# Neighbourhood attention: key and query tiles of 8 rows by 16 columns, and one exponential for two adjacent score banks

**Profile.** One profiled execution on the slowest core, in us unless ns is written; L12 is line 12 of the kernel. 1 busy time (PEld: TensorE's weight loads), 2 busy tenths in 40 slices (PEclk: granted clock), 3 DMA queues, 4 the chain that ended last, 5 costly groups with the idle time before them and its releaser, 6 DMA issues.

```text
span 1126.1 us, 18412 instructions; the slowest of 8 cores (1124.4 to 1126.1 us)
## 1 busy us (share of the span) xinstructions
PE 1076.0 (96%) x5755; PEld 532.5 (47%) x5866; DVE 583.1 (52%) x1003; ACT 540.7 (48%) x969; POOL 39.6 (4%) x56
## 2 busy tenths in 40 slices
PE   3899989999997999999999999999999999999998
PEld 2445456666544544444444444444444444444443
DVE  3577867777666544444444464616070707070707
ACT  3588879888697322222222346151606060606060
POOL 0000010000230000000000000000000000000000
PEclk9999999999999999999999999999999999999999
DMA  8685631351292942222100740040404040404007
GB/s 264 206 209 187 180 76 35 62 97 34 40 197 61 193 69 38 38 38 38 22 17 1 224 75 1 1 75 1 76 1 75 1 75 1 75 1 76 1 1 299
DMA packets 28284, 89.01 MB, mean 79 GB/s; under 512 B 2592, under 2 KB 15008, under 8 KB 21920
## 3 DMA queue, kind: packets, MB, share of 16 engines
q0 software_dynamic: 7072, 36.96, 20.1%
q1 hardware_dynamic: 21120, 50.86, 14.6%
HBM read 110.10 MB, written 12.58 MB: 109 GB/s over the span
## 4 chain that ended last, share of the span: by engine, by line
PE 85%; ACT 5%; issue 4%; DVE 3%; DMA 1%; ACTq 0%; SPq 0%; DVEq 0%
PE ps L804 20%; PE ps L816 20%; PE ps L740 15%; PE ps L754 5%; PE ps L781 5%; PE ps L551 4%; PE ps L577 3%; PE ps L517 3%; PE ps L751 2%; PE ps L512 2%; PE ps L590 1%; PE ps L608 1%; DMA arena<-w_qkv 1%; ACT arena L946 1%; PE ps L460 1%
## 5 line engine op out<-in xcount | busy, mean ns | idle before, releaser
L1255 DVE TENSOR_TENSOR arena<-ps,arena 128x512 f32<-128x512 f32 x256 | 176.6, 691 | 255.9 <-PE ps L816 224.3
L804 PE MATMUL ps<-arena 128*128 128x512 bf16 x1004 | 221.6, 379 | 1.1
L816 PE MATMUL ps<-arena 128*128 128x512 bf16 x1003 | 221.2, 379 | 1.1
L1012 ACT ACTIVATE arena<-ps 128x512 f32<-128x512 f32 x128 | 76.3, 596 | 242.6 <-PE ps L804 242.2
L740 PE MATMUL ps<-arena 128*128 128x512 bf16 x752 | 179.9, 379 | 0.8
L816 PEld LDWEIGHTS ps<-arena 128*128 128x128 bf16 x1024 | 100.4, 98 | 120.7
L804 PEld LDWEIGHTS ps<-arena 128*128 128x128 bf16 x1024 | 100.0, 98 | 121.0
L978 ACT ACTIVATE arena<-ps,vec 128x512 f32<-128x512 f32 x96 | 66.0, 687 | 179.5 <-PE ps L740 179.5
L1220 DVE TENSOR_TENSOR arena<-arena,ps 128x512 f32<-128x512 f32 x96 | 66.0, 688 | 130.5 <-PE ps L754 93.2
L740 PEld LDWEIGHTS ps<-arena 128*128 128x128 bf16 x768 | 75.1, 98 | 90.4
L921 ACT ACTIVATE arena<-ps 128x512 bf16<-128x512 f32 (+1 forms) x184 | 86.4, 557 | 6.2 <-PE ps L577 5.5
(11 more groups left out here) (121 smaller groups left out, 968.1 us busy)
## 6 DMA issues: line engine op xcount, KB each, us to landing
arena<-xT SPq DMA_DIRECT2D x22, 1024.0 KB, 10.2
arena<-w_ff POOLq DMA_DIRECT2D x16, 1024.0 KB, 13.2
arena<-w_gate POOLq DMA_DIRECT2D x8, 1024.0 KB, 10.8
y<-arena SPq DMA_DIRECT2D x15, 512.0 KB, 2.9
arena<-w_qkv SPq DMA_DIRECT2D x6, 1024.0 KB, 15.1
xscratch<-arena SPq DMA_DIRECT2D x64, 64.0 KB, 2.1
arena<-xscratch SPq DMA_DIRECT2D x2, 2048.0 KB, 27.7
arena<-nabias POOLq DMA_DIRECT2D x4, 832.0 KB, 9.0
```

Source lines behind the costliest of these rows:

```text
L804: ins = e.matmul(ff_bank(g)[:], lhsT=w1s[s][:, k, fc * 128:(fc + 1) * 128], rhs=h2T[:, k, tb * 512:(tb + 1) * 512], start=(k == 0), stop=( ...
L816: ins = e.matmul(ff_bank(g)[:], lhsT=w2s[s][:, fc, d * 128:(d + 1) * 128], rhs=aTs[s][:, fc, tb * 512:(tb + 1) * 512], start=(fc == 0), st ...
L1012: e.activation(out=t, in_=ff_bank(48 * grp + i)[:], func=AF.Relu).then_inc(a_rl, 1)
L1255: e.tensor_tensor(out=x1[tb][:, d, :], in0=ff_bank(g)[:], in1=x1[tb][:, d, :], op=ALU.add).then_inc(v_f2, 1)
```

**Starting point.**

| What | Value |
| --- | --- |
| Median time before | 1128.85 us |
| Time of the profiled execution | 1127.65 us |
| Span of its slowest core | 1126.1 us |
| TensorE busy | 1076.0 us (96%) |
| VectorE busy | 583.1 us (52%) |
| ScalarE busy | 540.7 us (48%) |
| GpSimd busy | 39.6 us (4%) |
| Chain that ended last, by engine | PE 85%, ACT 5%, issue 4%, DVE 3% |

**Reference program.**

```python
def neighbourhood_attention_2d(q, k, v, rpb):      # 8 heads x 64
    r = jnp.arange(rows); rs = jnp.clip(r - wr // 2, 0, rows - wr)
    c = jnp.arange(GRID_W); cs = jnp.clip(c - NA_WIN_COLS // 2, 0, GRID_W - NA_WIN_COLS)
    ...
    s = jnp.einsum('brchd,brwkhd->bhrcwk', qg, kb).astype(jnp.float32) * scale
    s = s + bias[None].astype(jnp.float32)
    s = jnp.where(col_valid[:, None, :], s, NEG_INF)
    p = jax.nn.softmax(s, axis=(-2, -1)).astype(v.dtype)
    o = jnp.einsum('bhrcwk,brwkhd->brchd', p, vb)
...
# layer: x + (sig(g_na)*y_na + sig(g_f)*y_f + sig(g_mem)*y_mem) @ w_out, then x + relu(RMSNorm(x) @ w_ff1)^2 @ w_ff2
```

**Change tried.** Tokens are stored in another order, in which a tile of 128 keys or queries covers 8 rows by 16 columns instead of 2 rows by 64 columns. A unit then needs 3, 4 or 5 key tiles: per pair of heads 3, 3, 5, 5 for the four edge tiles and 4 for the other twelve. The key tiles are read with a stride of two elements. The query tiles, which interleave other parts of the token order, are gathered by GpSimd with 22 small copies for each head (before: one copy for each head on VectorE). The bias table, 26 blocks of 128 columns for each pair of heads, becomes 32 blocks for the edge tiles and 24 for the others, and the exponentials of both are taken on ScalarE. PSUM is one tensor, so that one exponential covers two adjacent banks. The copy to `oT` becomes two copies of 64 columns. The query projections of the last token block come earlier, and the DFT table is loaded later. The column DFT's results are copied in three pieces for each bank instead of two.

```diff
+def stored_tokens():
+
+    pos = np.arange(4096)
+    j, i = pos // 32, pos % 32
+    side = np.where(j < 64, j // 8 % 2, j // 4 % 2)
+    row = np.where(j < 64, j // 16 * 8 + j % 8, j // 8 * 4 + j % 4)
+    return row, np.array(OCT)[side, i // 16, i % 2] + i % 16 // 2
...
+def key_tiles(tl):
+
+    if tl < 4:
+        first = 0 if tl < 2 else 12
+        return [first + c for c in ((3, 0, 1), (1, 2, 3))[tl % 2]] + ([16, 17] if tl >= 2 else [])
+    rb, s = (tl - 4) // 4, tl % 4
+    return [4 * b + c for b in (rb, rb + 1) for c in ((s - 1) % 4, s)]
+
+
+def first_chunk(tl):
+
+    return (0, 3, 6, 11)[tl] if tl < 4 else (0, 4, 8, 4)[tl % 4]
+
+
+def tile_parts(tl):
+
+    if tl < 4:
+        return [(0 if tl < 2 else 7, 2 * (tl % 2) + n) for n in range(2)]
+    rb, s = (tl - 4) // 4, tl % 4
+    return [(2 * rb + 1, s), (2 * rb + 2, s)]
...
-         + _mixed(_K2[:2], _Q2[:2], _vt(12, 2)) + _mixed(_K2[2:], _Q2[2:]) + _mixed(_Q3[:2], _K3[:2], _vt(14, 2))
-         + _mixed(_Q3[2:], _K3[2:], [("k", 4, 0), ("k", 4, 2)]) + _vt(16, 2))
+         + _mixed(_K2[:2], _Q2[:2], _vt(12, 2)) + _mixed(_K2[2:], _Q2[2:]) + _Q3 + _mixed(_K3[:2], _K3[2:], _vt(14, 2))
+         + [("k", 4, 0), ("k", 4, 2)] + _vt(16, 2))
...
+def exp_groups(n):
+
+    cnt, first = SB[n + 1] - SB[n], SB[n] % 4
+    if first == 3:
+        return [(0, 1), (1, cnt - 1)]
+    return [(0, 2)] + [(2, 1)] * (cnt - 2)
...
-        ps = [st.enter_context(nc.psum_tensor("ps%d" % i, [128, 512], F32)) for i in range(8)]
-        psb = [p[:].bitcast(BF16) for p in ps]
+        psum = st.enter_context(nc.psum_tensor("psum", [128, 4096], F32))
+
+        ps = [psum[:, 512 * i:512 * i + 512] for i in (0, 1, 2, 7, 4, 5, 6, 3)]
+        psb = [p.bitcast(BF16) for p in ps]
...
-        nab = [reg(o, 3328).rearrange("p (c q) -> p c q", c=26) for o in (W0 + 26624, W0 + 15616)]
+        nabe = reg(W0 + 26624, 4096).rearrange("p (c q) -> p c q", c=2 * NE)
+        nabi = [reg(o, 3072).rearrange("p (c q) -> p c q", c=2 * NI) for o in (W0 + 14592, W0 + 38912)]
...
+        def tile_of(tokens, f):
+
+            return tokens[:, 256 * (f // 2) + f % 2:256 * (f // 2) + 256:2]
+
+        def own_part(base, grp, s):
+
+            o = base + 512 * (grp // 2) + 128 * (grp % 2)
+            if s % 2:
+                o += 128 * (s - 1)
+                return oTf[:, o:o + 128].rearrange("p (r x) -> p r x", r=4)[:, :, 16:32]
+            o, step = o + s // 2, 257 - s
+            return oTf[:, o:o + 2 * step].rearrange("p (h z) -> p h z", h=2)[:, :, 0:128].rearrange("p h (r x) -> p h r x", r=4)[:, :, :, 0:16:2]
...
-            e.wait_ge(p_it, len(ITEMS))
-            e.dma_start(out=ftab, in_=tab_d).then_inc(d_tab, 16)
...
+            e.wait_ge(v_pm, 64)
+            e.dma_start(out=ftab, in_=tab_d).then_inc(d_tab, 16)
...
+            def copy_queries(hp, hh):
+
+                pr = (H0, H1)[hh]
+
+                src = QT[pr, hp, :].rearrange("p (b h f r x) -> p b h f r x", b=4, h=2, f=2, r=4)
+                dst = qzz[hp % 2][pr, :, hh, :]
+                for edge in range(2):
+
+                    rows, tile = src[:, 3 * edge, :, edge, :, :], dst[:, 2 * edge:2 * edge + 2, :]
+                    e.tensor_copy(out=tile[:, :, 64:128].rearrange("p h (r x) -> p h r x", r=4), in_=rows[:, :, :, 16:32])
+                    for t in range(2):
+                        for h in range(2):
+                            par = (t + h) % 2
+                            e.tensor_copy(out=tile[:, t, 32 * h:32 * h + 32].rearrange("p (r x) -> p r x", r=4), in_=rows[:, h, :, par:16:2])
+                inner = dst[:, 4:16, :].rearrange("p (b s) q -> p b s q", s=4)
+                for half in range(2):
+                    rows, to = src[:, half:half + 3, :, 1 - half, :, :], inner[:, :, :, 64 * half:64 * half + 64]
+                    for h in range(2):
+                        ins = e.tensor_copy(out=to[:, :, 2 * h + 1, :].rearrange("p b (r x) -> p b r x", r=4), in_=rows[:, :, h, :, 16:32])
+                    for t in range(2):
+                        for h in range(2):
+                            par = (t + h) % 2
+                            ins = e.tensor_copy(out=to[:, :, 2 * t, 32 * h:32 * h + 32].rearrange("p b (r x) -> p b r x", r=4), in_=rows[:, :, h, :, par:16:2])
+                ins.then_inc(g_qc, 1)
...
-            e.dma_start(out=nab[0], in_=nab_d[0]).then_inc(d_nab[0], 16)
+            e.dma_start(out=nabe, in_=nabe_d[0]).then_inc(d_nabe, 16)
             e.wait_ge(p_it, LAST_Q + 1)
             e.memset(qzf[0].bitcast(F32), 0.0).then_inc(g_qz, 1)
+            e.wait_ge(g_qz, 1)
+            e.wait_ge(v_it, LAST_Q + 1)
+            copy_queries(0, 0)
+            e.wait_ge(p_ss, NBLK)
+            e.dma_start(out=nabi[0], in_=nabi_d[0]).then_inc(d_nabi[0], 16)
+            copy_queries(0, 1)
             e.wait_ge(p_it, len(ITEMS))
+            e.dma_start(out=nabi[1], in_=nabi_d[1]).then_inc(d_nabi[1], 16)
+            e.wait_ge(g_qc, 2)
             e.memset(qzf[1].bitcast(F32), 0.0).then_inc(g_qz, 1)
+            e.wait_ge(g_qz, 2)
             for hp in range(1, 4):
-                if hp == 1:
-                    e.wait_ge(v_it, len(ITEMS))
-                    e.wait_ge(v_h, 8 * NBLK)
-                else:
-                    e.wait_ge(v_pm, 16 * (hp - 1))
-                e.dma_start(out=nab[hp % 2], in_=nab_d[hp]).then_inc(d_nab[hp % 2], 16)
-            e.wait_ge(v_qz, 8)
+                e.wait_ge(v_pm, 16 * (hp - 1) + 4)
+                e.dma_start(out=nabe, in_=nabe_d[hp]).then_inc(d_nabe, 16)
+                if hp >= 2:
+                    e.wait_ge(p_s, SB[16 * (hp - 1)])
+                copy_queries(hp, 0)
+                copy_queries(hp, 1)
+                if hp < 3:
+                    e.wait_ge(v_pm, 16 * hp)
+                    e.dma_start(out=nabi[(hp + 1) % 2], in_=nabi_d[hp + 1]).then_inc(d_nabi[(hp + 1) % 2], 16)
+            e.wait_ge(g_qc, 8)
...
             def scores(n):
                 hp, tl = n // 16, n % 16
-                b0, nb, voff = na_band(tl)
+                tiles = key_tiles(tl)
                 if tl == 0:
-                    e.wait_ge(v_qz, 2 * hp + 2)
-                for j in range(nb):
+                    e.wait_ge(g_qc, 2 * hp + 2)
+                for j, f in enumerate(tiles):
                     use = SB[n] + j // 2
                     if j % 2 == 0 and use >= 4:
                         e.wait_ge(a_e, use - 3)
-                    f = b0 + j
-                    ins = e.matmul(ps[SCORE_BANKS[use % 4]][:, (j % 2) * 256:(j % 2) * 256 + 256], lhsT=KT[:, hp, f * 128:(f + 1) * 128],
+                    ins = e.matmul(ps[SCORE_BANKS[use % 4]][:, (j % 2) * 256:(j % 2) * 256 + 256], lhsT=tile_of(KT[:, hp, :], f),
                                    rhs=qzz[hp % 2][:, tl].rearrange("p h q -> p (h q)"), start=True, stop=True)
-                    if j % 2 == 1 or j == nb - 1:
+                    if j % 2 == 1 or j == len(tiles) - 1:
                         ins.then_inc(p_s, 1)
...
+            def bias_exp_edge(hp, piece):
+                if piece == 0:
+                    e.wait_ge(d_nabe, 16 * (hp + 1))
+                c = slice(8 * piece, 8 * piece + 8)
+                e.activation(out=nabe[:, c, :], in_=nabe[:, c, :], func=AF.Exp).then_inc(a_nabe, 1)
+
             def bias_exp(hp, piece):
                 if piece == 0:
-                    e.wait_ge(d_nab[hp % 2], 16 * (hp // 2 + 1))
-                c = slice(*((0, 7), (7, 14), (14, 20), (20, 26))[piece])
-                e.activation(out=nab[hp % 2][:, c, :], in_=nab[hp % 2][:, c, :], func=AF.Exp).then_inc(a_nab, 1)
+                    e.wait_ge(d_nabi[hp % 2], 16 * (hp // 2 + 1))
+                c = slice(8 * piece, 8 * piece + 8)
+                e.activation(out=nabi[hp % 2][:, c, :], in_=nabi[hp % 2][:, c, :], func=AF.Exp).then_inc(a_nabi, 1)
...
-                    e.activation(out=oT[:, hp, tl * 128:(tl + 1) * 128], in_=psb[OUT_BANKS[par]][:, 512:640], func=AF.Copy).then_inc(a_ot, 1)
+                    for half, (grp, c) in enumerate(tile_parts(tl)):
+                        dst = own_part(2048 * hp, grp, c)
+                        src = psb[OUT_BANKS[par]][:, 512 + 64 * half:576 + 64 * half]
+                        src = src.rearrange("p (r x) -> p r x", r=4) if c % 2 else src.rearrange("p (h r x) -> p h r x", h=2, r=4)
+                        ins = e.activation(out=dst, in_=src, func=AF.Copy)
+                    ins.then_inc(a_ot, 1)
                 if s < 64:
                     n, tl, par = s, s % 16, s % 2
-                    b0, nb, voff = na_band(tl)
+                    nb = len(key_tiles(tl))
                     if n >= 2:
                         e.wait_ge(v_pm, n - 1)
-                    for bi in range((nb + 1) // 2):
+                    for bi, cnt in exp_groups(n):
                         use = SB[n] + bi
-                        ncol = min(512, (nb - 2 * bi) * 256)
-                        e.wait_ge(p_s, use + 1)
```

(151 more changed lines are left out.)

2 lines of the change are left out of this document (removed).

**After the run.** The edit hardly moved the run time (-0.28%).

The changed kernel takes 1124.87 us at the median against 1127.95 us for the kernel before in the same set of runs: ratio 0.9972, 95% interval 0.9959 to 0.9986, which is 3.1 us faster. The profiled execution's span falls from 1126.1 to 1122.0 us on the slowest core, and from 1125.35 to 1120.8 us in the median of the cores. (Some executions of both kernels ran at a lower granted clock on one die; the ratio leaves them out, the medians do not.)

The account below looks back on a forecast made before the run. TensorE set the loop's end, with ScalarE expected to take over; the loop ending 8 us earlier, less 1 to 2 us given back after it, left about 1122 us, between 1107 and 1135 us 8 times in 10.

Parts of the forecast that it names:

- TensorE's saving: Attention loop: 56 fewer score matmuls save 8.0 us and 112 fewer output matmuls 5.3 us, 13 us, if strided key reads are free.
- ScalarE's sum: Attention loop: ScalarE's gains and losses add to +7 us, or about -2 us if the small copies overlap.
- The two copies to `oT`: Attention loop, ScalarE: one 0.30 us copy becomes two of perhaps 0.25 us, up to 16 us more.
- its other two terms: Attention loop, ScalarE: wider exponentials give back about 26 us; the bias table's exponentials cost 18 us more.
- The bias pieces: Attention loop, ScalarE: exponentials of the bias grow from 78 blocks to 192, 18 us more.
- the lower of the two sums: Attention loop: ScalarE's work changes by about -2 us if the small copies overlap as neighbours do now.
- ScalarE takes over as the limit: Attention loop: ScalarE keeps about 125 to 132 us of work while TensorE falls to about 122 us.
- with waits of the present size: Attention loop: if waits stay as they are, it ends between 3 and 13 us earlier, taken as 8 us.
- the way to the other side: Query gathering: 44 GpSimd copies at 1 us exceed 34 us of 16 units; kernel near 1165 us; slower by over 2%: 0.09.
- the third piece of the column copies: After the loop: the third piece of each column copy gives back about 1 to 2 us.

**Why the prediction was right, and which terms were off.**

The prediction was 1122 us, with 1107 to 1135 us, and "within 2%"; the kernel took 1124.87 us, 3.1 us (0.28%) faster than before. The direction holds, the size is about half of the 7 us forecast. That the time lies in the range owes something to the range's width, 28 us for a gain of 3 us: several terms were off, some of them to opposite sides.

**The main cause.** The new tiles need fewer score and output matmuls: TensorE's busy time in the attention loop, from first to last score matmul, fell by 10.2 us (131.0 to 120.8 us, medians of the cores). Its idle time there rose by 4.7 us (5.1 to 9.8 us), so that the loop fell only from 136.2 to 130.5 us. Two things that came with the change held back the rest. The exponentials of the bias table on ScalarE cost 6.0 us: with nearly all of their columns left out the loop takes 124.5 us (the kernel before had some in its loop too; what their growth alone costs was not tried). And the wide exponential cost 2.0 us: with the tiles kept and one exponential for each bank the loop takes 128.5 us and the kernel 1122.06 us. With both taken away the loop takes 120.2 us and the kernel 1112.20 us.

**TensorE's saving.** The prediction took off 8.0 us for 56 score matmuls and 5.3 us for 112 output matmuls, 13 us in all, by a mean price. Over the whole run the score matmuls' busy time fell from 45.1 to 38.7 us and the output matmuls' from 29.3 to 25.9 us: 9.8 us. The mean price holds the end of each row of matmuls, which stays when one is dropped: five score matmuls took 0.71 us together and four take 0.60 us, so one fewer saves 0.11 us and not 0.142 us. The strided reading of the keys cost nothing (0.27 us a score matmul in both, and 0.10 us a weight load).

**ScalarE's sum.** The prediction said that exponentials give back 26 us; they gave 18.7 us (86.4 to 67.6 us busy). It did not say from what: 12.4 us of it is the smaller number of key tiles, and 6.4 us the width. The two copies to `oT` cost 4.3 us more (19.2 to 23.5 us), not 16 us, because a pair of neighbouring copies takes 0.34 us together. (By its own figures, two of 0.25 us for one of 0.30 us in 64 units, it should have counted 12.8 us; and the 16 with its other two terms, -26 and +18, make +8, not +7.) The bias pieces rose by 15.4 us over the whole run, from 14.9 to 30.3 us; 18 us were counted for the loop. In all, ScalarE's busy time in the loop fell by 3.1 us (118.3 to 115.2 us), near the lower of the two sums, -2 us; the three measured terms alone add to +1.0 us, with overlaps between them not in it. That ScalarE takes over as the limit does not show in busy time: it is busy for 115.2 of 130.5 us and TensorE for 120.8 us. ScalarE holds TensorE back by when its results come.

**The step that was most off** is how the loop's gain was drawn from busy time: "with waits of the present size" it was to be between 3 and 13 us, taken as 8 us, and it was 5.7 us. The waits did not keep their size. Behind each exponential stands a copy that frees a PSUM bank, and TensorE's wait for that copy grew from 1.0 to 5.9 us (core 3). It takes two causes together: with one exponential for each bank the wait is 4.8 us, with nearly no exponentials of the bias table 3.7 us, and with both of these 1.0 us again.

The wide exponential costs by its late start. It starts only when both of its banks are full. It saves 0.06 us of ScalarE time for a pair of banks against two neighbouring ones (1.02 against 1.08 us), and starts 0.2 us later (0.69 us after the first score matmul against 0.48 us). The loop goes by units (one pair of heads and one tile of 128 queries), and in 24 of the 64 ScalarE also takes a piece of 1024 columns of the bias table. Late in the loop, a pair of units without such a bias piece takes 2.26 + 1.67 = 3.93 us with the wide exponential and 2.10 + 1.67 = 3.77 us without; where a bias piece fills ScalarE the pairs are level, 2.45 + 1.86 = 4.31 against 2.39 + 1.91 = 4.30 us (starts of the transposes in the timelines).

The Trainium skill, page "Perfetto Trace Analysis", section "Optimizing Scalar/DVE Operations", states both sides of this: larger operations can help an engine that is saturated, and if Scalar or Vector are not saturated but leave gaps on other engines, "breaking up instructions may allow work to be completed sooner". The runs agree with the second: splitting gained 4.3 us of the loop where ScalarE was busy for 97.2 of 124.5 us, and 2.0 us where it was busy for 115.2 of 130.5 us. That the wide one wins on a full engine, no run here shows.

**It is not the order of the copy alone, nor the amount of work alone.** With the copy moved ahead of the exponential, ScalarE's work is the same (115.7 us in the loop) and the loop takes 135.2 us. The exponential feeds VectorE's product as well, and the waits fit that delaying it costs more than the early copy gains.

**GpSimd, the way to the other side,** did not come about. The 44 small copies of a pair of heads, priced at up to 1 us each, took 12.1 us together (167.1 to 179.2 us in the trace), well inside the 33 us of 16 units, and no score matmul waited for them. While they ran, though, a pair of units without a bias piece took about 4.1 us against 3.93 us late in the loop, where there are none; no run isolates this.

**Behind the loop** the prediction gave back 1 to 2 us for the third piece of the column copies. The column DFT took only 0.3 us more (10.8 to 11.1 us), but the gated merge took 1.0 us more at the median of the cores (248.7 to 249.7 us), and 0.35 us was lost ahead of the DFT. On five of the eight cores TensorE stands still for 0.6 to 1.7 us inside an accumulation some 2 us into the merge (and for 0.3 us on a sixth), at an instruction for which the profile shows no wait. The kernel before shows no such gap; the kernel with single banks has it on five cores too, with 2.0 to 2.5 us, and in the four variants of the changed kernel that were run the merge takes 249.4 to 250.8 us. What causes it was not tried and stays open. The start of the loop came 1.0 us earlier at the median of the cores, which was not forecast.

**What to carry to other kernels.**

Price an instruction twice: by the engine time that it saves, and by when its result is ready. One wide instruction over two buffers waits for the second buffer, and where neighbouring instructions overlap anyway it saves little; here it lost 2.0 to 4.3 us, and came out level only in the units where ScalarE was full. And a loop in which two engines are both nearly full takes back a part of what one engine saves: here TensorE shed 10.2 us of work and the loop 5.7 us.

**What the runs showed of the hardware that was not expected.**

Two neighbouring ScalarE exponentials of 512 columns from PSUM take 1.08 us from the start of the first to the end of the second, though each shows 0.60 to 0.66 us; the mean of one overstates what a row of them costs. GpSimd's strided copies took 0.24 us for 32 columns, 0.27 us for 96 and 0.58 us for 192. While they ran (200 to 212 us), VectorE's product of 1024 columns took 0.78 us instead of 0.69 us (180 to 192 us, GpSimd idle). The Trainium skill, page "Perfetto Trace Analysis", section "Optimizing Scalar/DVE Operations", says that GpSimd and VectorE share a read port; the slowdown fits that, but no run here isolates it.
